# Sparse attention: V products of four steps together, in cycles of 512, 128, 384 and 256 keys

**Trace summary.** One profiled execution on the slowest core, in us unless ns is written; L12 is line 12 of the kernel. 1 busy time (PEld: TensorE's weight loads), 2 busy tenths in 40 slices (PEclk: granted clock), 3 DMA queues, 4 the chain that ended last, 5 costly groups with the idle time before them and its releaser, 6 DMA issues.

```text
span 1426.5 us, 21022 instructions
## 1 busy us (share of the span) xinstructions
PE 1412.2 (99%) x7707; PEld 1185.3 (83%) x7707; DVE 882.8 (62%) x1660; ACT 667.3 (47%) x1179; POOL 614.9 (43%) x435
## 2 busy tenths in 40 slices
PE   9999999999999999999999999999999999999998
PEld 7888889878778888889997787888888888888886
DVE  4335995566663375843567677862273978777776
ACT  5454555567673333253433567763235433322342
POOL 5433654444353454154442366653416332333330
PEclk9999999999999999999999999999999999999999
DMA  6322433203102676869672210004375333333221
GB/s 213 95 74 89 143 100 87 69 13 94 45 1 74 207 241 196 283 197 314 234 241 72 75 31 2 2 2 162 104 237 180 131 106 107 107 105 104 88 88 59
DMA packets 89114, 170.30 MB, mean 119 GB/s; under 512 B 7031, under 2 KB 22978, under 8 KB 89026
## 3 DMA queue, kind: packets, MB, share of 16 engines
q1 hardware_dynamic: 79298, 140.72, 31.4%
q10 hardware_dynamic: 9728, 28.39, 5.5%
HBM read 148.12 MB, written 20.97 MB: 119 GB/s over the span
## 4 chain that ended last, share of the span: by engine, by line
PE 94%; DVE 3%; DMA 1%; ACT 1%; issue 1%; POOL 1%; SPq 0%; POOLq 0%; DVEq 0%; ACTq 0%
PE bank L1052 59%; PE bank L1744 9%; PE bank L1329 5%; PE bank L1321 5%; PE bank L1144 4%; PE bank L1114 3%; PE bank L975 3%; PE bank L1146 1%; PE bank L1012 1%; PE bank L1732 1%; PE bank L1563 0%; DVE xt_lo L3014 0%; DMA raw<-in_w_out 0%; DMA raw<-in_w_in 0%; DVE proj L3002 0%
## 5 line engine op out<-in xcount | busy, mean ns | idle before, releaser
L810 POOL TENSOR_TENSOR w_lo<-raw,w_hi 128x1024 fp32r<-128x1024 f32 (+3 forms) x185 | 437.4, 2376 | 489.2 <-ACT w_hi L1820 489.0
L1820 ACT ACTIVATE w_hi<-raw 128x1024 fp32r<-128x1024 f32 (+3 forms) x189 | 191.1, 1015 | 365.0 <-DMA raw<-in_w_in 167.0
L1052 PE MATMUL bank<-xt_hi,w_hi 128*128 128x512 f32 x560 | 221.3, 395 | 0.1
L1052 PE MATMUL bank<-xt_hi,w_lo 128*128 128x512 f32 x560 | 218.2, 390 | 0.0
L1052 PE MATMUL bank<-xt_lo,w_hi 128*128 128x512 f32 x560 | 218.0, 389 | 0.0
L1052 PE MATMUL bank<-w_hi,xt_hi 128*128 128x512 f32 (+2 forms) x520 | 191.3, 368 | 0.0
L1052 PE MATMUL bank<-w_lo,xt_hi 128*128 128x512 f32 (+2 forms) x520 | 189.2, 364 | 0.0
L1052 PE MATMUL bank<-w_hi,xt_lo 128*128 128x512 f32 (+2 forms) x520 | 189.2, 364 | 0.0
L1052 PEld LDWEIGHTS bank<-xt_hi,w_hi 128*128 128x128 f32 x560 | 105.2, 188 | 23.7 <-issue 2.2
L1052 PEld LDWEIGHTS bank<-xt_hi,w_lo 128*128 128x128 f32 x560 | 105.1, 188 | 22.2
L1052 PEld LDWEIGHTS bank<-xt_lo,w_hi 128*128 128x128 f32 x560 | 105.2, 188 | 21.3 <-issue 0.5
(11 more groups left out here) (457 smaller groups left out, 2959.5 us busy)
## 6 DMA issues: line engine op xcount, KB each, us to landing
raw<-in_w_in SPq DMA_DIRECT2D x72, 512.0 KB, 3.5
raw<-in_w_ff SPq DMA_DIRECT2D x36, 512.0 KB, 3.6
quarter_b<-in_w_ff SPq DMA_DIRECT2D x28, 512.0 KB, 3.4
raw<-in_w_in SPq DMA_DIRECT2D x24, 392.0 KB, 4.4
w_hi<-sums_hi SPq DMA_DIRECT2D x16, 512.0 KB, 5.6
w_lo<-sums_lo SPq DMA_DIRECT2D x16, 512.0 KB, 6.6
raw<-in_w_branch SPq DMA_DIRECT2D x12, 512.0 KB, 3.7
chunk_a<-in_w_out ACTq DMA_DIRECT2D x12, 512.0 KB, 4.9
```

Source lines behind the costliest of these rows:

```text
L810: pool.tensor_tensor(w_lo[:, slot, 0:halves, 0:width], raw[:, slot, 0:halves, 0:width], w_hi[:, slot, 0:halves, 0:width].bitcast(F32), ALU ...
L1052: ins = pe.matmul(o, lhs, rhs, start=st and j == 0, stop=en and j == 2)
L1820: act.activation(w_hi[:, slot, 0:halves, 0:width], raw[:, slot, 0:halves, 0:width], ACT.Copy)\
```

**Starting point.**

- time, median of 3 runs: 1428.48 us (1427.73 to 1428.56)
- profiled execution: time: 1428.32 us
- profiled execution: span: 1426.5 us, granted clock 0.999
- PE / PEld busy: 1412.2 us (99%) / 1185.3 us (83%)
- DVE / ACT / POOL busy: 882.8 (62%) / 667.3 (47%) / 614.9 us (43%)
- scores of the stage (first to last start): 817.9 to 953.3 us
- chain that ended last: PE 94%, DVE 3%

**Reference program.**

```python
def nsa_mixer(q, kc, vc, ks, vs, kw, vw, g_nsa, pe_k, pe_v, w_ck1, w_ck2, w_cv1, w_cv2):
    B, S = q.shape[:2]
    G, dh = N_KV_GROUPS, HEAD_DIM
    cos, sin = rope_tables_2(jnp.arange(S))
    q = apply_rope(q.reshape(B, S, N_HEADS, dh), cos, sin).reshape(B, S, G, HPG, dh)
    ...
    k_blk = ks.reshape(B, n_slc, SEL_BLOCK, G, dh).transpose(0, 3, 1, 2, 4)
    v_blk = vs.reshape(B, n_slc, SEL_BLOCK, G, dh).transpose(0, 3, 1, 2, 4)
    ...
    def block(s0):
        t = s0 + jnp.arange(Q_BLOCK_2)
        qb = lax.dynamic_slice_in_dim(q, s0, Q_BLOCK_2, axis=1)
        gb = lax.dynamic_slice_in_dim(gates, s0, Q_BLOCK_2, axis=1)
        s_c = jnp.einsum('bqghd,bngd->bghqn', qb, k_cmp) * scale
        p_c = masked_softmax(s_c, cmp_end[None, :] <= t[:, None])
        o_c = jnp.einsum('bghqn,bngd->bqghd', p_c, v_cmp)
    ...
        top_v, idx = lax.top_k(score, n_pick)
        sel_ok = top_v > 0.5 * NEG_INF
        idx_flat = idx.reshape(B, G, Q_BLOCK_2 * n_pick)
        k_sel = gather_blocks(k_blk, idx_flat).reshape(B, G, Q_BLOCK_2, n_pick * SEL_BLOCK, dh)
        v_sel = gather_blocks(v_blk, idx_flat).reshape(B, G, Q_BLOCK_2, n_pick * SEL_BLOCK, dh)
        key_pos = idx[..., None] * SEL_BLOCK + jnp.arange(SEL_BLOCK)
        ok = (sel_ok[..., None] & (key_pos <= t[:, None, None])).reshape(B, G, Q_BLOCK_2, n_pick * SEL_BLOCK)
        s_s = jnp.einsum('bqghd,bgqkd->bghqk', qb, k_sel) * scale
        p_s = masked_softmax(s_s, ok[:, :, None])
        o_s = jnp.einsum('bghqk,bgqkd->bqghd', p_s, v_sel)
        kwb = lax.dynamic_slice_in_dim(kw_pad, s0, win_len, axis=1)
        vwb = lax.dynamic_slice_in_dim(vw_pad, s0, win_len, axis=1)
        kpos = s0 - (WINDOW - 1) + jnp.arange(win_len)
        wmask = (kpos[None, :] <= t[:, None]) & (kpos[None, :] > t[:, None] - WINDOW) & (kpos[None, :] >= 0)
        s_w = jnp.einsum('bqghd,bkgd->bghqk', qb, kwb) * scale
        p_w = masked_softmax(s_w, wmask)
        o_w = jnp.einsum('bghqk,bkgd->bqghd', p_w, vwb)
        o = gb[..., 0:1] * o_c + gb[..., 1:2] * o_s + gb[..., 2:3] * o_w
        return o.reshape(B, Q_BLOCK_2, NSA_WIDTH)

    out = lax.map(block, jnp.arange(S // Q_BLOCK_2) * Q_BLOCK_2)
    return out.transpose(1, 0, 2, 3).reshape(B, S, NSA_WIDTH)
```

**Modification.** In stage "n" the steps of a pass go in cycles of four, with 512, 128, 384 and 256 keys (before: 512, 128, 512, 128, 384, 256, 384, 256). The transposes run four steps behind the scores. The V products of four steps are made together, at every fourth position. The transposes of the 128-key and the 384-key step lie side by side in a bank and are copied as one tile of 512 columns. Scores of at most 256 columns share a bank, so that bank 2 has room for the compressed branch of the second group, which is made in quarters at positions 19, 23, 27 and 31 and no longer has positions of its own. The last two weight pairs are split behind the stage on GpSimd, and on ScalarE while the stage drains. The steps at which parts of the compressed softmax run are moved. Stages "a" and "b" keep their order.

```diff
--- before.py
+++ after.py
@@ -66,16 +66,16 @@
 HEADS = 8
 WINDOWS = (2, 4, 8, 16)
 
-SC, LAG_T, AHEAD = 8, 3, 3
+SC, LAG, AHEAD = 8, {"a": 3, "b": 3, "n": 4}, 3
 LARGE_SMALL = (3, 0, 2, 1)
 PER_GROUP = 32
-CMP_KEYS, CMP_ROWS = 22, 23
+CMP_KEYS, CMP_ROWS, CMP_BANK = (19, 23), (27, 31), 2
 
...
 KEY_TURNS = ("q4", "q5", "q6", "q7", "m0", "m2")
-CMP_MAX, CMP_SHIFT, CMP_EXP = (1, 1, 25, 31), (1, 1, 27, 35), (1, 1, 29, 37)
-CMP_SUM, CMP_NORM, CMP_T = (2, 9, 33, 41), (4, 11, 35, 43), (7, 15, 39, 47)
+CMP_MAX, CMP_SHIFT, CMP_EXP = (1, 1, 27, 35), (1, 1, 31, 39), (1, 1, 33, 41)
+CMP_SUM, CMP_NORM, CMP_T = (3, 11, 35, 43), (5, 13, 37, 45), (11, 19, 43, 51)
 SCORE_BANKS, TURN_BANK = ((0, 1), (2, 3)), 6
 
 
@@ -466,6 +466,12 @@
             first = {0: (4, 5), 1: (6, 7), 2: (4, 5)}.get(pos) if stage == "b" else None
             return first or SCORE_BANKS[pos % 2]
 
+        def score_places(stage, pos):
+
+            if stage == "n":
+                return (((0, 0), (1, 0)), ((2, 0), (2, 256)), ((3, 0), (0, 0)), ((1, 0), (1, 256)))[pos % 4]
+            return [(b, 0) for b in score_banks(stage, pos)]
+
         def causal_mask(i):
             return causal[:, (TT - 1 - i) * P:S]
 
@@ -514,8 +520,7 @@
         for g in range(2):
             for pair in range(HEADS // 2):
                 add_pass("n", [nsa_unit(g, pair, i, kind, odd)
-                               for large, small in (LARGE_SMALL[0:2], LARGE_SMALL[2:4])
-                               for kind in (1, 2) for i in (large, small) for odd in range(2)],
+                               for kind in (1, 2) for i in LARGE_SMALL for odd in range(2)],
                          z=None, y=proj[:, pair, Q2 + S * g:Q2 + S * g + S])
 
         def sc_slots(stage):
@@ -565,12 +577,20 @@
 
         def applied_at(stage, pos):
 
-            both = (pos - 1, pos) if pos % 2 else ()
-            return [p for p in (entry(stage, q) for q in both) if is_step(p)]
+            if stage == "n":
+                rest = pos == len(ORDER[stage]) + LAG[stage]
+                of = range(pos - 8, pos - 4) if pos % 4 == 3 else (pos - 5,) if rest else ()
+            else:
+                of = (pos - LAG[stage] - 2, pos - LAG[stage] - 1) if pos % 2 else ()
+            return [p for p in (entry(stage, q) for q in of) if is_step(p)]
+
+        def place_of(p):
+
+            return (p - p_n) % 4 if p >= p_n else None
 
         def heads_first(stage, pos):
 
-            behind = [entry(stage, pos - LAG_T - n) for n in (2, 3)]
+            behind = [entry(stage, pos - LAG[stage] - n) for n in (2, 3)]
             return stage == "b" and pos % 2 == 0 and all(e in TURNS for e in behind)
 
         def turns_first(stage, pos):
@@ -591,7 +611,9 @@
             return "D" if u % 2 == 0 else "A"
 
         def copies(who, through):
-            return sum(copier(u) == who for u in range(through + 1))
+            if place_of(through // 2) == 1:
+                through += 2
+            return sum(copier(u) == who and place_of(u // 2) != 1 for u in range(through + 1))
 
         def wait_copied(eng, u):
             if u >= 0:
@@ -844,9 +866,6 @@
                         pool.tensor_tensor(sc_c[:, :, z], sc_c[:, :, z],
                                            csum[:, :, z].unsqueeze(3).to_broadcast([P, TT, HEADS // 2, 32]), ALU.mult)\
                             .then_inc(sem["cmp_normed"], 1)
-                    if stage == "n" and u - u0 == 2 * CMP_KEYS:
-                        for p in (PAIR_M2 + 14, PAIR_M2 + 15):
-                            split(p, p % RING, 2, S)
                     if stage == "b" and u - u0 in (20, 28):
                         p = PAIR_MERGE + (10 if u - u0 == 20 else 11)
                         split(p, p % RING, 2, S)
@@ -913,6 +932,8 @@
             for p in range(PAIR_M2 + 12, PAIR_M2 + 14):
                 split(p, p % RING, 2, S)
             attention("n")
+            for p in range(PAIR_M2 + 14, PAIR_M2 + 16):
+                split(p, p % RING, 2, S)
             split_run(PAIR_M2 + 16, PAIR_OUT2, S)
             split_out(PAIR_OUT2)
             split_run(PAIR_FF, PAIR_FF + 4, S)
@@ -1137,10 +1158,10 @@
                         transposes([(r_cols[:, t, :], P, P) for t in range(TT)])(bank[4]).then_inc(sem["r_turned"], 1)
                 return before
 
-            def scores(u, b):
+            def scores(u, b, c=0):
 
                 w = UNITS[u]
-                o = bank[b][:, 0:w["k"].shape[-1]]
+                o = bank[b][:, c:c + w["k"].shape[-1]]
                 ins = pe.matmul(o, w["q"], w["k"], start=True, stop=w["k_lo"] is None)
                 if w["k_lo"] is not None:
                     ins = pe.matmul(o, w["q"], w["k_lo"], start=False, stop=True)
@@ -1148,11 +1169,20 @@
 
             def step_scores(stage, pos):
 
-                p, banks = entry(stage, pos), score_banks(stage, pos)
-                if pos == 2:
+                p, places = entry(stage, pos), score_places(stage, pos)
+                u0 = STAGE_UNITS[stage][0]
+                if pos == 2 and stage != "n":
                     pe.wait_ge(sem["masked"], 2 * entry(stage, 0) + 2)
-                scores(2 * p, banks[0])
-                scores(2 * p + 1, banks[1])
+                for n, (b, c) in enumerate(places):
+                    if stage == "n":
+                        units_back = ((3, 2), (7, 8), (7, 4), (5, 6))[pos % 4][n]
+                        if 2 * p + n - units_back >= u0:
+                            pe.wait_ge(sem["masked"], 2 * p + n - units_back + 1)
+                    if stage == "n" and pos % 4 == 1 and n == 0:
+                        for steps_, s in ((CMP_KEYS, "cmp_evicted"), (CMP_ROWS, "cmp_taken")):
+                            if pos - 2 in steps_:
+                                pe.wait_ge(sem[s], 3 + steps_.index(pos - 2))
+                    scores(2 * p + n, b, c)
 
             xt = (xt_hi, xt_lo)
 
@@ -1315,10 +1345,10 @@
 
             def turn(u, src):
 
-                n_all = UNITS[u]["n"]
+                n_all, c = UNITS[u]["n"], P if place_of(u // 2) == 2 else 0
                 for t in range(-(-n_all // P)):
                     n = min(P, n_all - t * P)
-                    ins = pe.transpose(bank[TURN_BANK + u % 2][0:n, t * P:(t + 1) * P], src[:, t * P:t * P + n], ident)
+                    ins = pe.transpose(bank[TURN_BANK + u % 2][0:n, c + t * P:c + (t + 1) * P], src[:, t * P:t * P + n], ident)
                 ins.then_inc(sem["probs_t"], 1)
 
             def apply_tile(u, t, src):
@@ -1370,8 +1400,9 @@
 
                 p, sc_of = entry(stage, pos), sc_slots(stage)
                 if is_step(p):
-                    wait_copied(pe, 2 * p - 2)
-                    wait_copied(pe, 2 * p - 1)
+                    if place_of(p) != 2:
+                        wait_copied(pe, 2 * p - 2)
+                        wait_copied(pe, 2 * p - 1)
                     for u in (2 * p, 2 * p + 1):
                         pe.wait_ge(sem["normed"], u + 1)
                         turn(u, sc_of[u % SC])
@@ -1407,7 +1437,7 @@
                 n = len(ORDER[stage])
 
                 def before(kt):
-                    for pos in {0: (n,), 1: (n + 1, n + 2), 2: (n + 3,)}.get(kt, ()):
+                    for pos in {0: (n,), 1: (n + 1, n + 2), 2: (n + 3,), 3: (n + 4,)[:LAG[stage] - 3]}.get(kt, ()):
                         position(stage, pos)
                     if then is not None:
                         then(kt)
@@ -1415,49 +1445,46 @@
 
             def position(stage, pos):
                 p0, p1 = pairs_in(stage)
-                prob_of = prob_slots(stage)
+                prob_of, lag = prob_slots(stage), LAG[stage]
                 nsa = stage == "n"
                 entry_strip_, half_no = ENTRY[stage]
                 e, two_back = entry(stage, pos), entry(stage, pos - 2)
-                entering = pos == LAG_T
+                entering = pos == lag
                 if entering:
-                    wait(pe, sem["masked"], 2 * two_back + 2)
+                    if not nsa:
+                        wait(pe, sem["masked"], 2 * two_back + 2)
                     if stage != "b":
                         pe.wait_ge(sem["gate_half"], half_no)
                 if turns_first(stage, pos) or entering:
-                    turn_step(stage, pos - LAG_T)
+                    turn_step(stage, pos - lag)
                 if entering and stage == "b":
                     pe.wait_ge(sem["gate_half"], half_no)
-                if pos == LAG_T + 1 and stage == "b":
+                if pos == lag + 1 and stage == "b":
                     strip_scaled(entry_strip_)
                 if e is not None and pos >= AHEAD:
-                    if two_back == "keys":
-                        pe.wait_ge(sem["cmp_evicted"], 4)
-                    elif two_back == "rows":
-                        pe.wait_ge(sem["cmp_taken"], 4)
-                    elif two_back in TURNS:
+                    if two_back in TURNS:
```

(93 more changed lines are left out.)

**Estimate beforehand.** The prediction took TensorE's in-order stream, busy 20.00 of 20.00 us, to set the stage's pace. It summed 6 + 1.5 + 1 - 1 = 7.5 us saved, so 1421 us, 8 in 10 between 1415.5 and 1427.

**Effect.** Run time stayed within half a per cent, up by 0.49%.

The changed kernel took 1434.98 us (1434.10 to 1436.17, 6 runs); the kernel before, run beside it, took 1428.33 us. The ratio is 1.0049, with a 95% interval of 1.0039 to 1.0060: slower by 0.5% or 6.65 us, where 1421 us had been forecast.

What follows compares the result with a forecast made beforehand.

Steps and rivals of the forecast that it cites:

- What the change removes is switching: TensorE's weight loads at changes to or from V products: about half of 66 waits go, saving 5.4 to about 7 us.
- The transposes one step later and the joint copy: In the stage: later transposes remove most of GpSimd's 1.5 us; three copies per cycle, not four, on VectorE and ScalarE, worth little.
- The rival named in the prediction: VectorE's and ScalarE's in-order work chains through tighter buffers, costing 0.4 us in each of 16 cycles beyond savings: 1435 us; 0.09.
- Products and a transpose lie between, so I expect that hidden: At the four-step-deep score buffers: masks wait for transposes, each cycle's second score for a mask; expected hidden, no size given.
- Extra positions and GpSimd's slack: Two positions and GpSimd's 4.71 us weight splitting leave the stage: 1 to 2 us; later transposes remove most of 1.5 us.
- Entrance and drain: At the stage's start and end: perhaps 1 us lost through the tighter score buffers.
- the 7.5 us forecast: Whole kernel: the summed gain, 6 + 1.5 + 1 - 1 = 7.5 us, giving 1421 us.

**Why the prediction was wrong.**

**The main cause of the measured 1434.98 us.** About once per cycle of four steps TensorE stands ahead of the transposes of the 256-key step, 10.3 us in 13 waits at its matmuls, because the copies of the tile before (the 128-key and the 384-key step's transposes, now one tile of 512 columns) are late. They are late by their place in the order of the two engines: ScalarE's behind the 128-key step's exponentials, VectorE's behind that step's mask and an inverse that itself waits for ScalarE. With both copies moved ahead of these, and nothing else, those waits fell to 1.3 us and the kernel took 1425.98 us: 9.0 us less, more than the whole loss of 6.65 us. With ScalarE's copy alone moved they fell to 3.1 us and it took 1427.99 us. The Trainium skill, "PSUM — Partial Sum Buffer", section "Engine vs sequencer instructions", states that the queues of ScalarE and VectorE are strictly first in, first out; the traces agree: the tile was ready at 954.40 us and ScalarE began its copy at 955.56, after the exponentials of the 128-key step.

**"What the change removes is switching", 5.4 to 7 us: right.** The waits at the V products fell from 8.2 us in 34 to 5.4 us in 17. The transposes' short waits of 0.17 us are 9.7 + 6.5 - 13.6 = 2.6 us after, and in the kernel before 6.8 - (0.69 + 0.39 + 0.40) = 5.3 us. That is 13.5 us before and 8.0 us after: 5.5 us saved. These are waits of the weight loads; TensorE's busy time fell by 4.9 us. A kernel with the V products made for two steps together took 1429.64 us, 3.7 us more than the one with early copies, but its copies stood late, so that this is no clean price of the switching.

**The transposes one step later and the joint copy, "neither sets the pace, so that is worth little": this step failed.** It took the mean load of VectorE and ScalarE, 81%, as slack. What counts is what they have to do between two points of TensorE's program. From the 512-key step's scores to the 256-key step's transposes TensorE used to make a group of V products as well; now it makes only scores and two steps' transposes, and all V products come after. In that interval the other two have to do the widest masks, the widest exponentials and the 512-column copies of the cycle, in order. In one cycle ScalarE is taken up with this from 952.16 to 956.13 us, one wait of 0.60 us for a mask included, while TensorE's weight loads are through with all that lies ahead of the transposes at 955.36. In the V products that follow, VectorE stands 1.90 us and ScalarE 1.74 us. The load in 20 us even fell, VectorE's from 16.21 to 14.03, while the waits grew. The rival named in the prediction had the right kind (copies, masks and exponentials chain through tighter buffers, 1435 us) and was given 9%. It hit the time, 0.4 us a cycle beyond what is saved against a measured 6.65 / 16 = 0.42, but no row stood behind that price and part of the loss has another cause, the late weights below; so the exact hit is in part luck. The waits of the transposes alone are 10.3 / 16 = 0.64 us a cycle at the matmuls.

**"Products and a transpose lie between, so I expect that hidden": right for what it spoke of, but it looked at the wrong buffer.** The prediction followed the score banks and the mask waits. TensorE waits for a mask once, 0.69 us at the entrance. The bank of the transposes, whose release needs two engines, was not followed.

**Extra positions and GpSimd's slack, 1 to 2 us and 1.5 us: most of these waits went, one only moved.** The waits of 0.69 and 0.39 us around the former positions are gone, and those of the weight loads for GpSimd fell from 1.9 us to 0.2 us in the kernel with early copies. The 0.84 us behind the compressed keys' matmuls is still there, now twice (861.23 and 870.07), as the keys are made in two quarters; the matmuls behind it show no wait. Not tested alone.

**Entrance and drain, "perhaps 1 us": too small.** The splits that moved behind the stage show no wait at the first strip. But the last V product also opens the DMA queue for the next strip's weights, and it moved 8.3 us back. TensorE's weight load stood 1.9 us for them, its matmul 1.5. With the early copies and the weights asked for ahead of that point the kernel took 1423.80 us, 2.2 us less than without the latter (1.5 us at equal clock). At the entrance two waits of 0.52 and 0.69 us stand where the kernel before had one of 0.43.

**The sum.** 20.3 us of weight-load waits before, - 5.5 for the switches, + 12.8 for the copies (the 13.6 without the 0.84 behind the compressed keys), + 1.9 for the late weights, and - 2.4 for the rest (GpSimd and the extra positions against the entrance): 27.1 us after. With both faults taken away the change gives 4.2 us against the kernel before (1428.02 to 1423.80); the 7.5 us forecast would have been too much even then.

**What to carry to other kernels.**

When work of the leading engine is gathered into larger groups, list what every other engine must finish between two neighbouring groups, in its own order, and compare that with the time the leading engine now spends there; a mean load of 81% did not tell it here. A buffer that two engines must empty is free only when the later of the two has come to its copy, so put such copies ahead of work that nobody waits for yet. And look for what else hangs on the last instruction of a stage, DMA queues above all, before its end is moved back.

**What the runs showed of the hardware and the profile that I had not expected.**

- The releaser named by the profile was not the one that cost most. In the changed kernel it put 9.7 us in 10 waits down to VectorE's copy and none to ScalarE's, but moving ScalarE's alone brought 7.0 us, and VectorE's after that 2.0 us. The ends of both instructions in the timeline (955.68 and 956.13, transposes at 956.20) had it right.
- A long wait for another engine may also stand under "issue": in two cycles 1.84 and 1.24 us ahead of the 256-key step's transposes. With the copies moved earlier the first is 0.55 us and the second is gone, so these were waits for the copies too.
- Idle time of the weight loads is not idle time of TensorE: 13.6 us at the loads were 10.3 us at the matmuls. The second count gave the steps of 7.2 and 1.8 us where the times moved by 7.0 and 2.0 us.
- In two of the traces (the weights asked for ahead, and the second home) the granted clock fell inside the stage, to 0.57 and 0.59 on the mean of 836 to 840 us. Where the weights were asked for earlier it was 1.00 from 834 to 836 us and 0.50 from 838 to 840 us, the lower of the two levels (1.2 GHz), after TensorE had stood 1.58 us; sixteen V products took 1.98 us there and 1.09 us in the changed kernel. The changed kernel had the same wait and kept its clock.
- Idle time can be moved along an engine without any effect: giving the 256-key step's probabilities a second home took 17.8 us of VectorE's waits for V products away, left 19.9 us of waits at its next copy, and the time at 1435.64 us.
